# A head's query projection placed ahead of the previous group's V sums, its transposes and scores left in the next group

## The chip, the cores and the metric

The kernel runs on one core of one Trainium2 chip. TensorE (PE) multiplies matrices into PSUM, VectorE (DVE), ScalarE (ACT) and GpSimd (POOL) work beside it, and POOL and SyncE (SP) issue transfers. Each engine runs its own list of instructions in order, and the lists meet only at semaphores. The metric is the device time of one execution in microseconds (us).

## The reference, cut to what matters

Four times a block of 128 tokens passes a PEER layer, a retrieval of experts by product keys (two layers, two blocks of tokens). For each of 8 heads the query of a token is scored against two lists of 128 keys, the best 16 sums are kept, and 16 rows of a table u and 16 rows of a table v are gathered for each token.

```python
q = (xt @ w_q).reshape(t, PEER_HEADS, 2, PEER_HALF)
s = jnp.einsum("thpd,hpnd->thpn", q, sub_keys).astype(jnp.float32)
s1, i1 = lax.top_k(s[:, :, 0], PEER_TOPK)
s2, i2 = lax.top_k(s[:, :, 1], PEER_TOPK)
...
top_s, pos = lax.top_k(cand, PEER_TOPK)
...
g = jax.nn.softmax(top_s, axis=-1).astype(xn.dtype)
...
u = jnp.take(u_tab, ic, axis=0)
a = jnp.einsum("cd,chkd->chk", xc, u)
w = gc * jax.nn.gelu(a, approximate=False)
vv = jnp.take(v_tab, ic, axis=0)
return jnp.einsum("chk,chkd->cd", w, vv)
```

Around it stand a short convolution or a forgetting attention, an attention into 256 memory tokens, and norms.

## The kernel before

The retrieval is cut into 64 groups: 4 phases (`ph`, one for each layer and block of tokens) of 16 groups (`g`), and a group is 8 of the 16 experts of a head, for 128 tokens. So two groups serve one head. A group q needs 8 gathers of u rows and 8 of v rows, 0.5 MB each, which POOL issues in one round, v and u in turn: v rows of group q into `v_ring`, u rows of group q+1 into `u_ring`. A v gather waits until its slot of the ring was used by the group before (`v_added`, counted by PE's V sums).

In a group DVE forms 8 dot products of u rows with the token (`dots`, L998). ACT makes `gelus` of them, multiplies by the head's gates and writes seven diagonal matrices (`diag`, L596). PE adds `diag` times `v_ring` into `acc`: 14 matmuls (L783; 28 rows of the trace), "the V sums" below. The eighth row is added by DVE (L1025).

All other work is a list of steps. `make_schedule` writes by hand which step stands in which group (`side[ph, g]`), and every engine walks the same list: PE does the side steps of a group and then its V sums; ACT does a group's gelu and diagonals, then the side steps, then the exponential of the gates; DVE mixes the parts of a head's selection with the dot products of a group.

One such step is `("route", ph, h)`, the selection of head h. On PE it is
- the query projection (`tokens_out`, L753): 8 matmuls of 128x256, weights from a ring of five 1 MB pieces that SP loads; 16 rows of the trace,
- a wait for ACT's copy of the query to `q_rows` (L690), and two transposes (L880) into the same PSUM bank,
- a wait for ACT's copy of these to `pq` (L692), and two score matmuls against the keys (L885; 4 rows of the trace).

DVE then selects (L1251 to L1324), which ends in the row numbers `idx_all` and the `gates`. Small results of PE go through four PSUM banks in turn (`place_tiles`: the bank that was used longest ago). The transposes and the scores lie in the bank of their query. PE counts each finished tile in one semaphore, which other engines wait for:

```python
def done(ins):
    ins.then_inc(tile_filled, 1)
def filled(eng, key):
    eng.wait_ge(tile_filled, TILE[key] + 1)
```

Of the kernel before, what the change touches and what calls it, by code (L numbers as in the profile page):

```python
# [91 lines left out]
def make_schedule():  # L92

    def attn(ph, *ks):
        return [("attn", ph, k) for k in ks]

    def out(ph, *cols):
        return [("out", ph, i) for i in cols]  # L100

    def conv(c, *parts):
        return [("in", c, int(p[1]), p[0]) for p in parts]

    def rms(*step):
        return ("rms", step)


    chunk0 = [*conv(0, "b0"), ("mem_k", 0), *conv(0, "u1"), ("in_q",), ("mem_v", 0), *attn(0, 0), *conv(0, "c1"),
              *attn(0, 1), *conv(0, "b1"), *attn(0, 2), *conv(0, "u2"), *attn(0, 3), *conv(0, "c2"), ("keys", 0),  # L110
              *conv(0, "b2"), *out(0, 0, 1, 2, 3)]
    chunk1 = [*conv(1, "b0", "u1", "c1"), *attn(1, 0), *conv(1, "b1"), *attn(1, 1), *conv(1, "u2"), *attn(1, 2, 3)]
    pe_start = [("consts",), rms("xnorm", 0), ("xnorm", 0), *conv(0, "u0"), rms("xnorm", 1), ("xnorm", 1),
                *conv(1, "u0"), rms("mem_rows", 0, 0), ("mem_rows", 0, 0),
                *conv(0, "c0"), rms("mem_rows", 0, 1), ("mem_rows", 0, 1), *chunk0, *conv(1, "c0"),
                rms("ffn", 0), ("ffn", 0), ("route", 0, 0), *chunk1]
    start = [("consts",), rms("xnorm", 0), ("xnorm", 0), rms("xnorm", 1), ("xnorm", 1), rms("mem_rows", 0, 0),
             *conv(0, "u0"), ("mem_rows", 0, 0), rms("mem_rows", 0, 1), *conv(1, "u0"), ("mem_rows", 0, 1),
             *conv(0, "c0"), *chunk0, rms("ffn", 0), ("ffn", 0), *conv(1, "c0"), ("route", 0, 0),
             *chunk1]  # L120
    side = {(ph, g): [] for ph in range(PHASES) for g in range(GROUPS)}

    side[0, 0] += [*conv(1, "c2", "b2"), ("route", 0, 1), *out(1, 0, 1)]
    side[0, 1] += [*out(1, 2, 3), rms("ffn", 1)]
    side[0, 2] += [("ffn", 1)]
    side[0, 5] += [("mem_rows", 1, 0)]
    side[0, 7] += [("mem_rows", 1, 1)]
    side[0, 1][0:0] = [("route", 0, 2)]
    for h in range(3, HEADS):
        side[0, 2 * h - 4] += [("route", 0, h)]  # L130
    for h in range(HEADS):
        side[0, (3, 5, 7, 9, 11, 12, 13, 14)[h]] += [("route", 1, h)]
    side[0, 4] += [rms("mem_rows", 1, 0)]
    side[0, 6] += [rms("mem_rows", 1, 1)]
    side[0, 12] += [("mem_k", 1)]
    side[0, 13] += [("mem_v", 1)]
    side[0, 14] += [("keys", 1)]
    for ph in (2, 3):
        c = ph - 2
        mix = {g: side[ph - 1, g] for g in range(GROUPS)}  # L140
        mix[0] += [rms("norm", c)]
        mix[1] += [("norm", c), ("k", c, 0), ("k", c, 1), ("k", c, 2)]
        mix[2] += [("v", c, 0), ("v", c, 1), ("v", c, 2), ("forget", c)]
        mix[3] += [("qf", c, 0), ("qf", c, 1), ("qf", c, 2), ("qf", c, 3)]
        mix[4] += attn(ph, 0, 1, 2)
        mix[5] += attn(ph, 3, 4)
        mix[6] += attn(ph, 5, 6)
        mix[7] += attn(ph, 7, 8)
        mix[8] += attn(ph, 9) + out(ph, 0, 1, 2, 3) + [rms("ffn", ph)]
        mix[9] += [("ffn", ph)]  # L150
    for h in range(7):
        side[1, 9 + h] += [("route", 2, h)]
        side[2, 9 + h] += [("route", 3, h)]
    side[2, 0] += [("route", 2, 7)]
    side[3, 0] += [("route", 3, 7), ("final", 0)]
    return pe_start, start, side


# [8 lines left out]
def step_tiles(step):  # L167
# [26 lines left out]
               ([("y", ph, k - 2)] if k >= 2 else [])  # L194
    if kind == "ffn":
        return [("fT", step[1], i) for i in range(2)]
    if kind == "route":
        return [("q", *step[1:]), ("qT", *step[1:]), ("sc", *step[1:])]
    return []


# [5 lines left out]
def place_tiles():  # L207

    bank, turn, last = {}, {}, [-1] * NT_START
    count = [0] * NT_START  # L210
    for n, t in enumerate(TILES):
        if t[0] in ("qT", "sc"):
            bank[t], turn[t] = bank["q", t[1], t[2]], turn["q", t[1], t[2]]
            continue
        open_banks = range(NT_START if n < TILE["fT", 0, 0] else NT)
        b = min(open_banks, key=lambda i: last[i])
        bank[t], turn[t] = b, count[b]
        last[b] = n
        count[b] += 1
    return bank, turn, count  # L220


# [2 lines left out]

NOW = [("route", 0, 0), ("route", 0, 1)]
ROUTES = [s[1:] for s in STEPS if s[0] == "route"]
LAST_ROUTE = {ph: [r for r in ROUTES if r[0] == ph][-1] for ph in range(PHASES)}


# [31 lines left out]
def trunk(nc, x, mem, g_mix, w_in_a, conv_w, w_in_b, w_out, g_mem, w_mem_kv, g_kv, w_kv, b_f, g_ffn,  # L262
# [27 lines left out]
    with ExitStack() as ctx:  # L290
# [120 lines left out]
        def bank(key):  # L411
            return banks[BANK[key]]

        def filled(eng, key):
            eng.wait_ge(tile_filled, TILE[key] + 1)
# [158 lines left out]
        def _(act):  # L574
# [28 lines left out]
            def copy_tile(key, dst, src):  # L603
                filled(act, key)
                empties(act.activation(dst, src, ACT.Copy), key)  # L605

            def side(step):
# [42 lines left out]
                elif kind == "attn":  # L650
# [30 lines left out]
                    if k >= 2:  # L681
                        key = ("y", ph, k - 2)
                        if ph >= 2 and k == 2:
                            filled(act, ("out", ph - 2, 3))
                        copy_tile(key, yT[:, pairs[k - 2], P * c:P * c + P], bank(key)[:, 0:P])
                elif kind == "route":
                    _, ph, h = step
                    n = ROUTES.index((ph, h))
                    filled(act, ("q", ph, h))
                    act.activation(q_rows[:, :], bank(("q", ph, h))[:, 0:PC], ACT.Copy).then_inc(q_copied, 1)  # L690
                    filled(act, ("qT", ph, h))
                    act.activation(pq[:, :, :],  # L692
                                   bank(("qT", ph, h))[:, PC:2 * PC].rearrange("p (a b) -> p a b", a=2), ACT.Copy)\
                       .then_inc(pq_made, 1)
# [37 lines left out]
        def _(pe):  # L732
# [55 lines left out]
            def side(step):  # L788
# [74 lines left out]
                elif kind == "ffn":  # L863
                    ph = step[1]
                    pe.wait_ge(xffn_made, ph + 1)
                    for i in range(2):
                        transposes(("fT", ph, i), [xffn[:, ph % 2, P * k:P * k + P] for k in range(4 * i, 4 * i + 4)])
                elif kind == "route":
                    _, ph, h = step
                    n = ROUTES.index((ph, h))  # L870
                    if h == [r[1] for r in ROUTES if r[0] == ph][0]:
                        for i in range(2):
                            emptied(pe, ("fT", ph, i))
                        for i in range(4):
                            emptied(pe, ("key", ph // 2, i))
                    tokens_out(("q", ph, h), lambda k: fT[:, ph % 2, k, :])
                    t = same_bank(("qT", ph, h))[:, PC:2 * PC]
                    pe.wait_ge(q_copied, n + 1)
                    for a in range(2):
# [510 lines left out]
```

## Time and profile before

| | |
|---|---|
| three runs, us | 1922.97, 1927.51, 1930.43 (median 1927.51) |
| the profiled execution, us | 1909.85, its span 1908.1 |
| busy, share of the span | PE 72%, DVE 56%, POOL 53%, ACT 25% |
| HBM traffic | 617.17 MB read, 324 GB/s with what is written, over the span |
| TensorE's mean granted clock | 0.849 of full speed |

Times in the trace are us from the start of the span. A busy share is a mean over stages with different limits, so no engine's share alone says what sets the time. PE's rows have modelled ends; the moments at which a waiting engine starts are recorded.

### The profile page before, as it was taken

What the parts mean: (1) busy time and instruction counts of PE and PEld (TensorE: products, weight loads), DVE (VectorE), ACT (ScalarE), POOL (GpSimd) and SP (SyncE); (2) the same over time, 40 slices, a digit from 0 to 9 for tenths busy, and PEclk for the clock granted to TensorE, in tenths of its full rate; (3) what the DMA queues carried; (4) which work ended last, traced back from release to release, by engine and by line L of the source; (5) the groups of instructions that cost most, each with busy time, mean ns of one, the idle gap of its engine ahead of it and who ended that gap; (6) DMA issues with size and microseconds to landing.
All of it is one profiled execution on the core that took longest, in us unless ns stands there. A gap on an engine that the chain in (4) does not pass through costs nothing.

```text
span 1908.1 us, 15617 instructions
## 1 busy us (share of the span) xinstructions
PE 1378.9 (72%) x4542; PEld 795.2 (42%) x4542; DVE 1068.4 (56%) x2535; ACT 469.4 (25%) x1420; POOL 1003.9 (53%) x1035
## 2 busy tenths in 40 slices
PE   8988756766785687789576888868765766667663
PEld 7876433433452455335333465434433332222221
DVE  3264857756754532555575835344765766444445
ACT  0212222322322212331322322233222222111111
POOL 0025556556455453555554653446655557666664
PEclk9999878878888787879787897879977878888888
DMA  9439988789789898789988999679998789999997
GB/s 335 140 134 333 333 300 322 287 317 335 278 331 396 307 356 320 286 306 389 398 311 309 383 397 335 253 288 345 390 350 313 286 302 377 371 369 371 369 367 289
DMA packets 224520, 619.21 MB, mean 325 GB/s; under 512 B 18945, under 2 KB 90683, under 8 KB 224443
## 3 DMA queue, kind: packets, MB, share of 16 engines
q0 software_dynamic: 147456, 536.94, 74.0%
q1 hardware_dynamic: 76987, 81.36, 13.0%
q8 instruction: 35, 0.57, 0.1%
q14 instruction: 42, 0.34, 0.1%
HBM read 617.17 MB, written 1.05 MB: 324 GB/s over the span
## 4 chain that ended last, share of the span: by engine, by line
PE 34%; issue 16%; DVE 16%; another core or an unknown queue 15%; POOL 10%; ACT 7%; DMA 2%; SPq 0%; DVEq 0%; ACTq 0%; POOLq 0%
PE tile L753 14%; PE acc L783 13%; DVE u_ring L998 8%; POOL v_ring L535 5%; POOL u_ring L535 5%; ACT diag L596 3%; ACT gelus L590 2%; PE tile L885 1%; DMA u_ring<-in_peer_u_dram,idx_all 1%; PE tile L912 1%; PE tile L880 1%; PE tile L775 1%; PE tile L916 1%; ACT L582 1%
## 5 line engine op out<-in xcount | busy, mean ns | idle before, releaser
L783 PE MATMUL acc<-v_ring,diag 128*128 128x512 f32 x1764 | 865.5, 648 | 137.3 <-issue 65.0
L535 POOL DMA_INDIRECT v_ring<-in_peer_v_dram,idx_all x512 | 502.7, 982 | 593.2 <-PE acc L783 384.5
L998 DVE CUSTOM_DVE_ANT_0 u_ring<-u_ring,xf 128x1024 f32<-128x1024 f32 x512 | 610.1, 1213 | 195.0 <-DMA u_ring<-in_peer_u_dram,idx_all 179.1
L535 POOL DMA_INDIRECT u_ring<-in_peer_u_dram,idx_all x512 | 499.5, 976 | 296.6 <-issue 146.1
L783 PEld LDWEIGHTS acc<-v_ring,diag 128*128 128x128 f32 x1764 | 362.3, 211 | 611.4 <-issue 607.8
L880 PE MATMUL tile<-ident,q_rows 128*128 128x128 f32 x64 | 20.3, 416 | 234.8 <-ACT q_rows L690 185.2
L1251 DVE MAX8 topv<-tile 128x8 f32<-128x128 f32 x64 | 15.9, 290 | 229.9 <-PE tile L885 193.5
L596 ACT ACTIVATE diag<-ident,gelus 128x128 f32<-128x128 f32 x441 | 135.8, 388 | 2.1
L582 ACT ACTIVATE gelus<-dots 128x8 f32<-128x8 f32 x64 | 13.3, 208 | 458.4 <-issue 289.5
L753 PE MATMUL tile<-w_ring,fT 128*128 128x256 f32 x480 | 110.1, 383 | 6.4 <-issue 5.3
L880 PEld LDWEIGHTS tile<-ident,q_rows 128*128 128x128 f32 x64 | 8.6, 189 | 247.6 <-ACT q_rows L690 194.0
L753 PEld LDWEIGHTS tile<-w_ring,fT 128*128 128x128 f32 x480 | 91.8, 192 | 30.2 <-issue 17.7
L590 ACT ACTIVATE gelus<-gelus,gates 128x1 f32<-128x1 f32 x512 | 102.0, 281 | 5.8 <-remote 2.5
L753 PE MATMUL tile<-hT,w_ring 128*128 128x128 f32 (+1 forms) x544 | 78.8, 308 | 32.3 <-issue 31.0
L1025 DVE SCALAR_TENSOR_TENSOR xres<-v_ring,gelus,xres 128x1024 f32<-128x1024 f32 x71 | 91.2, 1285 | 14.4 <-DMA v_ring<-in_peer_v_dram,idx_all 13.0
L753 PEld LDWEIGHTS tile<-hT,w_ring 128*128 128x128 f32 x544 | 74.5, 215 | 37.7 <-issue 34.5
L700 ACT ACTIVATE gexp<-best,gstat 128x16 f32<-128x16 f32 x32 | 9.8, 307 | 271.4 <-issue 137.7
L690 ACT ACTIVATE q_rows<-tile 128x256 f32<-128x256 f32 x32 | 12.3, 384 | 220.6 <-remote 194.4
L1224 DVE TENSOR_SCALAR prob<-tile,csum 128x128 f32<-128x128 f32 (+1 forms) x24 | 8.9, 412 | 95.4 <-PE tile L916 49.3
L753 PE MATMUL tile<-w_ring,yT 128*128 128x256 f32 x224 | 53.4, 399 | 7.1 <-ACT yT L605 4.3
L582 ACT ACT_TABLE_LOAD x45 | 57.7, 1283 | 0.8
L753 PEld LDWEIGHTS tile<-w_ring,yT 128*128 128x128 f32 x224 | 44.8, 202 | 14.7 <-issue 8.2
(167 smaller groups left out, 1101.7 us busy)
## 6 DMA issues: line engine op xcount, KB each, us to landing
w_ring<-in_peer_wq_dram SPq DMA_DIRECT2D x23, 1024.0 KB
w_ring<-in_w_out_dram SPq DMA_DIRECT2D x12, 1024.0 KB
w_ring<-in_w_kv_dram SPq DMA_DIRECT2D x12, 1024.0 KB
u_ring<-in_peer_u_dram,idx_all POOLq DMA_INDIRECT x512
v_ring<-in_peer_v_dram,idx_all POOLq DMA_INDIRECT x512
w_ring<-in_w_in_b_dram SPq DMA_DIRECT2D x8, 1024.0 KB
u_ring<-in_w_in_a_dram SPq DMA_DIRECT2D x4, 1024.0 KB, 12.1
w_ring<-in_w_mem_kv_dram SPq DMA_DIRECT2D x4, 1024.0 KB
```

The lines of the kernel that those rows point to most:

```text
L535: pool.indirect_dma_start(ring[:, s, :], None, rows_[:, :], bass.IndirectOffsetOnAxis(idx_all[:, col:col + 1], 0), element_offset=(ph // 2 ...
L582: act.activation(gelus[:, par * G:par * G + G], dots[:, par * G:par * G + G], ACT.Gelu)\
L590: act.activation(gelus[:, par * G + s:par * G + s + 1], gelus[:, par * G + s:par * G + s + 1], ACT.Copy, scale=gate[:, col + s:col + s + 1 ...
L596: act.activation(diag[:, par * G + s, :], ident[:, :], ACT.Copy, scale=gelus[:, par * G + s:par * G + s + 1]).then_inc(diag_made, 1)
L753: ins = pe.matmul(out_ap, lhs(k), rhs(k), start=(k == 0), stop=(k == KD - 1))
L775: ins = pe.transpose(t[:, P * i:P * i + P], b, ident[:, :])
L783: ins = pe.matmul(acc[:, 512 * n:512 * n + 512], diag[:, par * G + s, :], v_ring[:, s, 512 * n:512 * n + 512], start=(first and s == 0), s ...
L880: ins = pe.transpose(t[:, P * a:P * a + P], q_rows[:, P * a:P * a + P], ident[:, :])
L885: ins = pe.matmul(t[:, NKEY * a:NKEY * a + NKEY], pq[:, a, :], keysT[:, 2 * h + a, :], start=True, stop=True)
L912: ins = pe.matmul(t[:, hh, 0:width], q, keys, start=True, stop=not fox)
L998: dve.tensor_tensor_reduce(u_ring[:, s, :], u_ring[:, s, :], xf[:, :], 1.0, 0.0, ALU.mult, ALU.add, dots[:, par * G + s:par * G + s + 1])\
L1025: dve.scalar_tensor_tensor(out=row, in0=v_ring[:, s, :], scalar=gelus[:, par * G + s:par * G + s + 1], in1=row, op0=ALU.mult, op1=ALU.add) ...
```

## The change

The step `route` is split in two. `("query", ph, h)` is the projection on PE and the copy to `q_rows` on ACT. `("route", ph, h)` keeps the transposes, the copy to `pq`, the scores and, on DVE, the selection. For 28 of 32 heads the route stays in its group but moves to the front of the group's side steps, and the query moves to the end of the side steps of the group before, that is right in front of that group's V sums on PE. For (0,1) the query stands at the front of the first group and the route stays where it was; for (0,0), (2,0) and (3,0) both stay together. The bank of a query is kept out of the rotation until its scores are placed. The order of the heads, DVE's and POOL's lists and the order of the weight pieces stay as they were.

```diff
+    def queried(steps):
+        return [x for s in steps for x in ([("query", *s[1:]), s] if s[0] == "route" else [s])]
+
+    pe_start, start = queried(pe_start), queried(start)
+    side[0, 0][0:0] = [("query", 0, 1)]
+    for key in list(side):
+        for step in [s for s in side[key] if s[0] == "route" and s != ("route", 0, 1)]:
+            at = side[key].index(step)
+            ffn = ("ffn", step[1])
+            if step[1:] == (1, 0) or ffn not in side[key]:
+                side[key].remove(step)
+                side[key][0:0] = [step]
+                side[group_before(*key)].append(("query", *step[1:]))
+            else:
+                side[key][at:at] = [("query", *step[1:])]
...
+    held = set()
     for n, t in enumerate(TILES):
         if t[0] in ("qT", "sc"):
-            bank[t], turn[t] = bank["q", t[1], t[2]], turn["q", t[1], t[2]]
+            b = bank[t] = bank["q", t[1], t[2]]
+            turn[t] = turn["q", t[1], t[2]]
+            last[b] = n
+            if t[0] == "sc":
+                held.remove(b)
             continue
-        open_banks = range(NT_START if n < TILE["fT", 0, 0] else NT)
+        open_banks = [i for i in range(NT_START if n < TILE["fT", 0, 0] else NT) if i not in held]
...
+                elif kind == "query":
+                    _, ph, h = step
+                    filled(act, ("q", ph, h))
+                    act.activation(q_rows[:, :], bank(("q", ph, h))[:, 0:PC], ACT.Copy).then_inc(q_copied, 1)
                 elif kind == "route":
                     _, ph, h = step
-                    n = ROUTES.index((ph, h))
-                    filled(act, ("q", ph, h))
-                    act.activation(q_rows[:, :], bank(("q", ph, h))[:, 0:PC], ACT.Copy).then_inc(q_copied, 1)
                     filled(act, ("qT", ph, h))
...
+                elif kind == "query":
+                    _, ph, h = step
+                    if h == [r[1] for r in ROUTES if r[0] == ph][0]:
+                        for i in range(2):
+                            emptied(pe, ("fT", ph, i))
+                    tokens_out(("q", ph, h), lambda k: fT[:, ph % 2, k, :])
                 elif kind == "route":
                     _, ph, h = step
                     n = ROUTES.index((ph, h))
                     if h == [r[1] for r in ROUTES if r[0] == ph][0]:
-                        for i in range(2):
-                            emptied(pe, ("fT", ph, i))
                         for i in range(4):
                             emptied(pe, ("key", ph // 2, i))
-                    tokens_out(("q", ph, h), lambda k: fT[:, ph % 2, k, :])
```

PE's list before, in groups (1,11) and (1,12), where heads 2 and 3 of phase 2 are routed: the V sums of (1,11) (`acc`), then the whole route of head 3, then the V sums of (1,12).

```order
L880 MATMUL tile<-ident,q_rows 128x128 x2
L885 MATMUL tile<-keysT,pq 128x128 x2
L783 MATMUL acc<-v_ring,diag 128x512 x14
L753 MATMUL tile<-w_ring,fT 128x256 x8
L880 MATMUL tile<-ident,q_rows 128x128 x2
L885 MATMUL tile<-keysT,pq 128x128 x2
L783 MATMUL acc<-v_ring,diag 128x512 x14
```

The same place of the changed kernel (its lines are numbered some 29 higher):

```order
L909 MATMUL tile<-ident,q_rows 128x128 x2
L914 MATMUL tile<-keysT,pq 128x128 x2
L779 MATMUL tile<-w_ring,fT 128x256 x8
L809 MATMUL acc<-v_ring,diag 128x512 x14
L909 MATMUL tile<-ident,q_rows 128x128 x2
L914 MATMUL tile<-keysT,pq 128x128 x2
L779 MATMUL tile<-w_ring,fT 128x256 x8
L809 MATMUL acc<-v_ring,diag 128x512 x14
```

The projection went from behind the V sums of a group to in front of them, and now follows the scores of the head before; the transposes come directly behind V sums.

ACT's list before, from the diagonals of group (1,12) to those of (1,13): copies of query and transposes of one head, then the exponential for its gates.

```order
L596 ACTIVATE diag<-ident,gelus 128x128 x7
L690 ACTIVATE q_rows<-tile 128x256
L692 ACTIVATE pq<-tile 128x256
L700 ACT_TABLE_LOAD
L700 ACTIVATE gexp,gstat<-best,gstat 128x16
L582 ACT_TABLE_LOAD
L582 ACTIVATE gelus<-dots 128x8
```

The same place of the changed kernel:

```order
L621 ACTIVATE diag<-ident,gelus 128x128 x7
L718 ACTIVATE pq<-tile 128x256
L714 ACTIVATE q_rows<-tile 128x256
L726 ACT_TABLE_LOAD
L726 ACTIVATE gexp,gstat<-best,gstat 128x16
L607 ACT_TABLE_LOAD
L607 ACTIVATE gelus<-dots 128x8
```

The two copies changed places: the first now belongs to the head whose gates follow, the second to the next head.

## Rows read from the trace of the kernel before

**Rows 1.** Waits: engine, line, waited for: us in total, times, longest.

```profile
POOL v_ring L535 <- PE acc L783: 384.5, 82, 17.7
...
ACT q_rows L690 <- remote: 194.4, 27, 9.3
...
PE tile L880 <- ACT q_rows L690: 185.2, 22, 11.9
```

**Rows 2.** Timeline of PE, groups (1,11) and (1,12): start, us, work, [idle before, releaser].

```profile
952.85 14.48 PE L783 MATMUL acc<-v_ring,diag 128*128 128x512 f32 x28
967.17 3.62 PE L753 MATMUL tile<-w_ring,fT 128*128 128x256 f32 x16
979.74 0.69 PE L880 MATMUL tile<-ident,q_rows 128*128 128x128 f32 x2 [8.95 <-ACT q_rows L690]
980.90 1.22 PE L885 MATMUL tile<-keysT,pq 128*128 128x128 f32 x4 [0.47 <-ACT pq L692]
981.91 4.59 PE L783 MATMUL acc<-v_ring,diag 128*128 128x512 f32 x7
```

**Rows 3.** Timeline of ACT, the same stretch.

```profile
968.03 2.16 ACT L596 ACTIVATE diag<-ident,gelus 128x128 f32<-128x128 f32 x7
979.30 0.38 ACT L690 ACTIVATE q_rows<-tile 128x256 f32<-128x256 f32 x1 [9.11 <-remote]
980.46 0.38 ACT L692 ACTIVATE pq<-tile 128x256 f32<-128x256 f32 x1 [0.78 <-PE tile L880]
```

**Rows 4.** Timeline of DVE, where it starts head 2's selection.

```profile
953.10 0.50 DVE L1251 MAX8 topv<-tile 128x8 f32<-128x128 f32 x2 [10.61 <-PE tile L885]
```

**Rows 5.** Timeline of POOL: first and last of a round of 16 issues, first of the next.

```profile
956.74 0.94 POOL L535 DMA_INDIRECT v_ring<-in_peer_v_dram,idx_all  x1 [8.87 <-PE acc L783]
...
975.91 0.94 POOL L535 DMA_INDIRECT u_ring<-in_peer_u_dram,idx_all  x1 [0.30 <-issue]
985.49 0.94 POOL L535 DMA_INDIRECT v_ring<-in_peer_v_dram,idx_all  x1 [8.64 <-PE acc L783]
```

**Rows 6.** Windows of 2 us: busy of PE, PEld, DVE, ACT, POOL; PEclk; DMA share; GB/s.

```profile
956.00:958.00 2.00, 2.00 (x4) 0.86 (x3) 2.00 (x7) 0.00 (x0) 0.95 (x2) 0.63 0.01 4
...
972.00:974.00 2.00, 0.00 (x0) 0.00 (x0) 0.00 (x0) 0.00 (x0) 1.52 (x2) 1.00 1.02 416
...
976.00:978.00 2.00, 0.00 (x0) 0.00 (x0) 0.00 (x0) 0.00 (x0) 0.85 (x1) 0.50 1.03 414
```

**Rows 7.** Timeline of PE, groups (1,9) and (1,10).

```profile
886.38 5.08 PE L753 MATMUL tile<-w_ring,fT 128*128 128x256 f32 x16 [2.67 <-issue]
891.93 0.44 PE L880 MATMUL tile<-ident,q_rows 128*128 128x128 f32 x2 [0.47 <-ACT q_rows L690]
...
906.19 3.62 PE L753 MATMUL tile<-w_ring,fT 128*128 128x256 f32 x16
921.66 0.69 PE L880 MATMUL tile<-ident,q_rows 128*128 128x128 f32 x2 [11.85 <-ACT q_rows L690]
```

**Rows 8.** Timeline of PE, groups (1,15) and (2,0).

```profile
1062.20 14.42 PE L783 MATMUL acc<-v_ring,diag 128*128 128x512 f32 x28
1076.46 3.62 PE L753 MATMUL tile<-w_ring,fT 128*128 128x256 f32 x16
1082.97 0.44 PE L880 MATMUL tile<-ident,q_rows 128*128 128x128 f32 x2 [2.90 <-issue]
...
1084.90 1.92 PE L783 MATMUL acc<-v_ring,diag 128*128 128x512 f32 x2
```

**Rows 9.** Windows of one group each: columns as in the windows above.

```profile
909.00:938.00 29.00, 16.68 (x42) 8.21 (x41) 20.50 (x56) 8.48 (x27) 15.73 (x17) 0.76 1.03 403
...
1053.00:1076.00 23.00, 19.40 (x51) 10.18 (x50) 20.03 (x56) 8.14 (x25) 15.99 (x17) 0.85 1.00 378
```

**Rows 10.** Timelines of POOL and PE in an attention of phase 2.

```profile
765.48 0.94 POOL L535 DMA_INDIRECT v_ring<-in_peer_v_dram,idx_all  x1 [11.47 <-DVE dots L998]
...
776.47 0.49 PE L916 MATMUL tile<-tri,logf 128*128 128x128 f32 x2
777.02 0.48 PE L912 MATMUL tile<-kv_buf,qT 64*128 64x128 f32 x2
```

More of the change, by code:

```diff
@@ L196, in step_tiles @@
         return [("fT", step[1], i) for i in range(2)]
+    if kind == "query":
+        return [("q", *step[1:])]
     if kind == "route":
-        return [("q", *step[1:]), ("qT", *step[1:]), ("sc", *step[1:])]
+        return [("qT", *step[1:]), ("sc", *step[1:])]
     return []
@@ L219, in place_tiles @@
         count[b] += 1
+        if t[0] == "q":
+            held.add(b)
     return bank, turn, count
@@ L227 @@
 ROUTES = [s[1:] for s in STEPS if s[0] == "route"]
+assert ROUTES == [s[1:] for s in STEPS if s[0] == "query"]
 LAST_ROUTE = {ph: [r for r in ROUTES if r[0] == ph][-1] for ph in range(PHASES)}
```

## The prediction, made before the changed kernel had run

> **What bounds the kernel now.** I read the waits first, then the timelines of one steady group, then the transfer rate in windows of 2 us. Of the waits, three belong to one cycle: POOL waits 384.5 us for V sums before it may refill `v_ring`, ACT 194.4 us for something "remote" before it copies a query, and PE 185.2 us, in 22 waits of 8.4 us, for that copy [rows 1]. So there are 22 groups in which PE stands still for a query that it made itself, and nearly all that the change can give or cost lies there.
>
> In such a group the V sums start at 952.85, and the next ones at 981.91: a period of 29.06 us [rows 2]. In between, POOL's round starts at 956.74, 3.89 us after the V sums, and its last issue ends at 976.85 [rows 5]. The V sums end at 967.33 and the projection at 970.79 by its rows [rows 2]; ACT's diagonals end at 970.19 [rows 3]. Yet ACT copies the query only at 979.30 [rows 3], 2.45 us after POOL's last issue. Then come 0.44 us to the transposes, 0.72 to `pq`, 0.44 to the scores, and about 1 us to the V sums [rows 2, 3]. The cycle is thus V sums, 3.9, round of issues, 20.1, release of the query, 2.45, then 2.6 of small steps.
>
> The strange link is the release of the query, 8.5 us behind its last row. PE isn't still at work on it: there is no PE row at 972 to 974, nor at 976 to 978, and the granted clock goes from 1.00 to 0.50 between them [rows 6]. What is full in that time is the transfers: 416 and 414 GB/s, share over 1.0, where they were drained (4 GB/s) at 956 to 958 [rows 6]. In the group whose query ended at 909.81, where the traffic never drained (403 GB/s over the whole group), PE waited 11.85 us [rows 7, 9]. I take it that PE's count of a finished tile reaches ACT late when it is made deep in a round of gathers. It isn't always so: at 1080.08 a query ended under such traffic and its transposes followed at 1082.97, and there V sums followed V sums in 22.70 us [rows 8].
>
> **The change, part by part.** Taken from in front of the V sums are the wait for the query's release, ACT's copy and the transposes behind it: 980.46 less 979.30, 1.16 us, if the release of the transposes takes over the query's late place [rows 3]. Put in front of the V sums is the projection. Its price is 3.62 us with TensorE at full clock, 5.08 in the dearest row [rows 2, 7]; both ends stay for the range, and I take 3.62, since PE idles only about 3 us ahead of it in my forecast, and after its idling from 970.79 the clock still stood at 1.00 at 972 to 974 [rows 6]. Nothing else grows in the steady groups: the instructions on ACT are the same two copies in the other order, and the query's copy for the next head (0.38) lies in time that ACT idles before the exponential.
>
> What decides is when the new first link is released. The transposes now stand right behind the V sums, so they end at 967.33 + 0.44 = 967.77 (0.44 is the warm row) [rows 2, 8]. That is 11.0 us into POOL's round [rows 5]. The projection's end lay 14.1 us into it. In an attention, a head counted at 776.96 was answered by the next row at 777.02, 11.5 us into a round that began at 765.48 [rows 10]; against that stands the late one of 909.81, in the traffic that hadn't drained. Bounds of this release: nothing late at all, and late until 2.45 us behind POOL's round.
>
> With a prompt release ACT copies `pq` when its diagonals are done, 970.19; the scores start at 970.19 + 0.44 and take 0.7 to 1.2, the projection 3.62, and the V sums start at about 975.2 instead of 981.91, 6.7 us earlier. That would be a period of 22.4. The transfers allow less: a group moves 16 gathers and a weight piece, 8.39 + 1.05 = 9.44 MB, which is 23.4 us at the 403 GB/s of one group and 25.0 at the 378 of another [rows 9]. I take 24.5, a gain of 4.5.
>
> With a late release `pq` starts at 979.30, where the query's copy started. Scores come at 979.74 and take 1.0 to 1.2, then the projection with 3.62 to 5.08, so the V sums start at 984.4 to 986.0: 2.5 to 4.1 later, say 3.3.
>
> A short period keeps the transfers full, and full transfers make releases late; a late group lets them drain. So I expect a mixture, prompt in three groups of four: (3 x 4.5 - 3.3)/4 = 2.55 us per group, times 22 is 56 us. From the profiled 1909.85 this makes 1854. That execution lay 0.9% below the median of the three runs, so on their scale 1927.5 less 57 gives 1870.
>
> DVE's selection is not late by this: it started at 953.10 on the scores, and the diagonals of the next group followed at 968.03, 15 us later [rows 3, 4], while the V sums that need them waited till 981.91. In a period of 24.5 this chain still ends before its V sums; with the 9 us that it ends early now it can also stand some us of a late release of the scores.
>
> **Small parts.** At the start the projection of head 1 moves ahead of two other projections; a few us for the first round of gathers, once. In two groups with the memory projections PE is busy anyway, so that 3.62 in front of the V sums costs up to 7 us in all, and the removed wait returns about as much. The projection of the first head of phase 1 waits for DVE's copies of transposed tokens before the V sums of its group, but these need dot products from the same DVE stretch. Held bank: between the query and its scores PE makes only V sums, in `acc`, so that no tile waits for a bank. Weight pieces are freed earlier, in the same order. I set all of these to nothing, within 10 us either way.
>
> **Rivals.** (1) The release of the transposes is as late as the query's was, in nearly all groups: then 22 x 3.3 = 73 us are lost, 2000. For it: the 11.85 us wait, whose query was done no later in its round than the transposes would be now. Against it: the attention row, and the three us by which the transposes lie ahead of the old place. It decides from the point where more than 4.5/(4.5 + 3.3), 58%, of the groups are late; three in four late make 22 x 1.35 = 30, 1957.
>
> (2) The gain is given back: half of the groups late, 22 x 0.6 = 13 us gained, 1914, or a little more late, 1927. The wait then stands in front of `pq` instead of `q_rows`.
>
> (3) All releases prompt: 22 x 4.5 = 99, 1829, with the transfers as the bound, and POOL waiting little.
>
> (4) The projection's rows end too early, and PE truly works until 979.3. Then it would put 979.30 - 967.17 = 12.1 us in front of the V sums for 1.16 taken away; 11 us in each of 22 groups, some 2165. The Trainium skill, Perfetto Trace Analysis, section "Summary: the profiler window per engine type", says that TensorE's reported end is worked out from the size and is a model. Against this reading stand the clock that fell to 0.50 by 976 [rows 6], and a projection whose rows ended at 891.46 and whose transposes, with the copy between, followed at 891.93 [rows 7]. I keep it at 3 in 100.
>
> **How the numbers follow.** Forecast, mixture with a gain of 27 to 99 us (1829 to 1900): 0.52, its centre 1870. Given back (1900 to 1937): 0.20, of which the larger part within 0.5% of 1927.5, that is 1918 to 1937. Three in four late or thereabouts (1937 to 1962): 0.10. Late nearly everywhere (1962 to 2010): 0.15. The long projection: 0.03. A measurement of this kernel can tell about 0.5% from no change. Faster by more than that: 0.52 and a third of the second case, 0.58. Within: 0.14. Slower: 0.28. The range runs from 1835 to 1965 and leaves out the last two cases and a tip of the first; the forecast's own range is 1829 to 1900.
>
> **What would show it.** Right: `pq` starts within 1 us of the end of ACT's diagonals in most groups, the waits of ACT for "remote" (194) and of PE for `q_rows` (185) mostly vanish, V sums follow each other in 23 to 26 us, the traffic of a routed group shows 370 to 400 GB/s, and POOL's 384 us of waiting fall by 50 or more. Wrong: ACT's wait moves to `pq`, ending about 2.4 us behind POOL's last issue, PE waits for `pq` with 8 us at a time, and V sums follow in 32 to 33 us. The fourth rival would show as V sums that start 10 us or more behind the first projection row.

## The result

The changed kernel takes 1801.66 us (median of 10 runs, 1789.92 to 1820.46) where the kernel before takes 1923.67 (10 runs): a ratio of 0.9358, 95% interval 0.9321 to 0.9394. That is 6.4% faster. The forecast was 1870 us, with a range of 1835 to 1965; the direction was right, and the gain was a little over twice what was forecast. Medians here are of all executions, while a ratio and its interval leave out those in a slower state that the chip shows now and then, so the two need not agree exactly. The profiled execution has a span of 1790.1 us against 1908.1, 118 us less.

The waits of the changed kernel, in the columns of [rows 1]. Its lines are numbered 24 to 29 higher:

```profile
POOL v_ring L560 <- PE acc L809: 274.4, 75, 17.5
...
ACT q_rows L714 <- remote: 217.6, 20, 13.4
...
PE tile L914 <- ACT pq L718: 53.9, 13, 8.2
```

POOL waits 110 us less for V sums. PE's 185 us for the query's copy are down to 0.6; in their place PE waits 53.9 us for `pq`, which ACT copies when its diagonals are done. ACT's wait for "remote", the late release of the projection, is still there, and even longer: 217.6 us. It has not become shorter; in the steady groups it now passes while PE makes V sums.

The timeline of PE, then of ACT and of POOL, in one steady group of the changed kernel, to be read beside [rows 2], [rows 3] and [rows 5]:

```profile
880.28 12.18 PE L809 MATMUL acc<-v_ring,diag 128*128 128x512 f32 x28
892.29 0.38 PE L909 MATMUL tile<-ident,q_rows 128*128 128x128 f32 x2
898.57 1.22 PE L914 MATMUL tile<-keysT,pq 128*128 128x128 f32 x4 [5.90 <-ACT pq L718]
899.59 4.72 PE L779 MATMUL tile<-w_ring,fT 128*128 128x256 f32 x16
904.14 8.32 PE L809 MATMUL acc<-v_ring,diag 128*128 128x512 f32 x19
```

```profile
885.06 0.38 ACT L714 ACTIVATE q_rows<-tile 128x256 f32<-128x256 f32 x1 [10.38 <-remote]
...
896.10 2.15 ACT L621 ACTIVATE diag<-ident,gelus 128x128 f32<-128x128 f32 x7
898.16 0.36 ACT L718 ACTIVATE pq<-tile 128x256 f32<-128x256 f32 x1
908.27 0.38 ACT L714 ACTIVATE q_rows<-tile 128x256 f32<-128x256 f32 x1 [9.75 <-remote]
```

```profile
885.35 0.94 POOL L560 DMA_INDIRECT v_ring<-in_peer_v_dram,idx_all  x1 [3.05 <-PE acc L809]
...
905.19 0.94 POOL L560 DMA_INDIRECT u_ring<-in_peer_u_dram,idx_all  x1 [0.30 <-issue]
908.57 0.94 POOL L560 DMA_INDIRECT v_ring<-in_peer_v_dram,idx_all  x1 [2.45 <-PE acc L809]
```

V sums follow V sums in 23.86 us (880.28 to 904.14), where they took 29.06. The transposes end at 892.67, 7.3 us into POOL's round, and ACT copies `pq` in the moment its diagonals are done, with no idle time: 898.16. The projection in front of the V sums costs 4.72 us. It ends at 904.31, and its copy still comes at 908.27, 2.1 us behind POOL's last issue, beside the V sums. POOL itself waits 2.45 us for the first V sum, and its next round starts 23.22 us after this one.

Windows of two groups of the changed kernel, in the columns of [rows 9]:

```profile
885.00:908.00 23.00, 17.10 (x49) 9.87 (x48) 18.20 (x53) 7.57 (x22) 16.20 (x16) 0.85 1.03 401
908.00:931.00 23.00, 17.21 (x50) 9.97 (x49) 18.75 (x52) 7.58 (x22) 15.49 (x16) 0.85 1.03 402
```

The transfers never drain: share 1.03, 401 GB/s.

By the starts of ACT's gelu rows, the 18 groups from (0,4) to (0,12), (1,11) to (2,0) and (2,11) to (3,0) took 228.2, 138.3 and 144.8 us before, and take 190.9, 118.7 and 112.4 now: 89.3 us less, 5.0 in each. The stretch (0,12) to (1,0), with the memory projections, is 9.2 shorter, the groups (1,9), (1,10), (2,9) and (2,10) 10.1 together. From (1,0) to (1,9), where no step moved, the two executions differ by 12.1; a later execution of the changed kernel (`after_again`) took there just as long as the kernel before (274.4), so that difference is one between executions.

### The profile page after: what moved, and what is told of

Same layout as the page of the kernel before. It is cut to its first block, busy times and chain, and to the rows that moved or that the text cites. A ratio compares the mean times of both kernels' runs of the same rounds, so it can differ in the third digit from the quotient of the medians.

```text
span 1790.1 us, 15617 instructions
## 1 busy us (share of the span) xinstructions
PE 1375.8 (77%) x4542; PEld 810.6 (45%) x4542; DVE 1079.7 (60%) x2535; ACT 466.0 (26%) x1420; POOL 997.3 (56%) x1035
## 4 chain that ended last, share of the span: by engine, by line
PE 37%; POOL 16%; issue 14%; another core or an unknown queue 12%; DMA 10%; DVE 8%; ACT 3%; SPq 0%; DVEq 0%; POOLq 0%; ACTq 0%
PE acc L809 16%; PE tile L779 15%; POOL v_ring L560 8%; POOL u_ring L560 8%; DMA u_ring<-in_peer_u_dram,idx_all 7%; DVE u_ring L1027 4%; DMA v_ring<-in_peer_v_dram,idx_all 2%; PE tile L941 1%; DMA w_ring<-in_peer_wq_dram 1%; PE tile L801 1%; ACT diag L621 1%; PE tile L945 1%; PE xf L779 1%; ACT gelus L615 1%
## 5 line engine op out<-in xcount | busy, mean ns | idle before, releaser
L809 PE MATMUL acc<-v_ring,diag 128*128 128x512 f32 x1764 | 835.5, 630 | 140.4 <-issue 80.0
L560 POOL DMA_INDIRECT v_ring<-in_peer_v_dram,idx_all x512 | 494.0, 965 | 478.8 <-PE acc L809 274.4
L809 PEld LDWEIGHTS acc<-v_ring,diag 128*128 128x128 f32 x1764 | 349.4, 202 | 598.6 <-issue 586.7
L779 PE MATMUL tile<-w_ring,fT 128*128 128x256 f32 x480 | 146.8, 474 | 15.7 <-DMA w_ring<-in_peer_wq_dram 7.0
L779 PEld LDWEIGHTS tile<-w_ring,fT 128*128 128x128 f32 x480 | 117.2, 250 | 39.2 <-issue 13.3
L914 PE MATMUL tile<-keysT,pq 128*128 128x128 f32 x128 | 32.8, 399 | 124.2 <-issue 70.3
L714 ACT ACTIVATE q_rows<-tile 128x256 f32<-128x256 f32 x32 | 12.2, 382 | 282.2 <-remote 217.6
L914 PEld LDWEIGHTS tile<-keysT,pq 128*128 128x128 f32 x128 | 24.5, 270 | 131.8 <-issue 74.9
L1165 DVE TENSOR_TENSOR xres<-xres,tile 128x256 f32<-128x256 f32 x14 | 5.6, 419 | 62.6 <-remote 33.7
L1027 DVE DVE_READ_ACCUMULATOR2_ANT dots<- 128x1 f32 x512 | 42.0, 82 | 0.0
```

Of the source, the lines that this page charges most:

```text
L560: pool.indirect_dma_start(ring[:, s, :], None, rows_[:, :], bass.IndirectOffsetOnAxis(idx_all[:, col:col + 1], 0), element_offset=(ph // 2 ...
L779: ins = pe.matmul(out_ap, lhs(k), rhs(k), start=(k == 0), stop=(k == KD - 1))
L809: ins = pe.matmul(acc[:, 512 * n:512 * n + 512], diag[:, par * G + s, :], v_ring[:, s, 512 * n:512 * n + 512], start=(first and s == 0), s ...
L914: ins = pe.matmul(t[:, NKEY * a:NKEY * a + NKEY], pq[:, a, :], keysT[:, 2 * h + a, :], start=True, stop=True)
L1027: dve.tensor_tensor_reduce(u_ring[:, s, :], u_ring[:, s, :], xf[:, :], 1.0, 0.0, ALU.mult, ALU.add, dots[:, par * G + s:par * G + s + 1])\
```

## The experiments

The kernel before took between 1876 and 1930 us as the median of the several sets, so each ratio is to the kernel before of the same set.

**The projection behind the V sums, the transposes behind the projection (e1).** The order is V sums, projection of head h+1, transposes and scores of head h. The transposes so come later in POOL's round, and the projection stands behind the V sums again.

```diff
+    for key in side:
+        steps = side[key]
+        if steps and steps[-1][0] == "query" and steps[-1][1:] != (1, 0) and steps[0][0] == "route":
+            steps[:] = [steps[-1]] + steps[:-1]
     return pe_start, start, side
```

(ACT does the copy to `pq` before the copy to `q_rows` where both stand in a group.) What was expected:

> The changed kernel with each projection moved behind the V sums again, but ahead of the transposes of the head before it: V sums, projection of head h+1, transposes and scores of head h, V sums. The transposes so end about 4 us later, some 14 us into POOL's round of gathers, where the projection ended in the kernel before. Theory A (a tile counted late in POOL's round is released only about 2.4 us behind the round's last issue, whatever the tile): the copy to pq comes 2 to 3 us behind POOL's last issue, V sums follow each other in 28 to 29 us, 1880 to 1925 us. Theory B (what is released late is the projection, wherever it stands; transposes are released at once): pq is copied when ACT's diagonals are done, V sums follow in 23 to 24 us, 1795 to 1820 us.

Measured: 1868.55 us, ratio 0.9912 (0.9875 to 0.9950). PE, then POOL's last issue, then ACT:

```profile
949.68 13.75 PE L815 MATMUL acc<-v_ring,diag 128*128 128x512 f32 x28
963.27 3.62 PE L785 MATMUL tile<-w_ring,fT 128*128 128x256 f32 x16
966.72 0.38 PE L915 MATMUL tile<-ident,q_rows 128*128 128x128 f32 x2
976.51 1.22 PE L920 MATMUL tile<-keysT,pq 128*128 128x128 f32 x4 [9.41 <-ACT pq L722]
977.52 2.76 PE L815 MATMUL acc<-v_ring,diag 128*128 128x512 f32 x3
```

```profile
972.78 0.94 POOL L564 DMA_INDIRECT u_ring<-in_peer_u_dram,idx_all  x1 [0.30 <-issue]
```

```profile
976.07 0.38 ACT L722 ACTIVATE pq<-tile 128x256 f32<-128x256 f32 x1 [9.01 <-remote]
976.35 0.38 ACT L718 ACTIVATE q_rows<-tile 128x256 f32<-128x256 f32 x1
```

The same two transposes, 13.7 us into the round (which began at 953.40) and not 7.3, are released 9 us late, 2.35 us behind POOL's last issue. The period is 27.84 us. The release is that of theory A, the time and the period lie just under its 1880 and 28 us: in the steady groups what counts is the place in the round, not the tile. Nearly the whole gain is gone; what stays is about the 1.16 us per group of the query's copy and its transposes.

The place is not all of it. In group (0,13), one with memory projections, the transposes ended at 527.22, again 13.7 us into a round without a pause (it began at 513.52), and `pq` was copied at 527.26. In the group of a phase's first routed head, (1,9) and (2,9), it was copied as promptly. Why these counts came at once is not shown.

**Half of the transfers (e2 on the kernel before, e3 on the changed one).** Each gather takes 2 KB of a row and not 4 KB, of other rows; POOL issues as many.

```diff
-    u_rows = peer_u.rearrange("l n d -> (l n) d")
-    v_rows = peer_v.rearrange("l n d -> (l n) d")
+    u_rows = peer_u.rearrange("l n (a d) -> (l n a) d", a=2)
+    v_rows = peer_v.rearrange("l n (a d) -> (l n a) d", a=2)
...
-                    ring[:, s, :], None, rows_[:, :],
+                    ring[:, s, D // 2 * (q % 2):D // 2 * (q % 2) + D // 2], None, rows_[:, :],
```

> The kernel before, with every gather taking half a row (2 KB for each token in place of 4 KB, other rows of the tables; POOL issues as many gathers, and dot products and V sums work on half old data). So the transfers carry half, and POOL's work stays. Theory A1 (PE's count of a finished tile is held up by full transfers): the copy of the query follows the projection within 1 us, the period falls from 29 to some 25 us or less (3.9 + about 10.5 to the V sums' end + 3.6 + 2.6, or POOL's 20.1 + 4), 1790 to 1840 us. Theory A2 (it is held up by POOL's issuing itself, whatever is moved): the copy still comes 2 to 3 us behind POOL's last issue, the period stays at 27 to 29 us, 1870 to 1925 us.

> The changed kernel with the same half gathers. Theory A1 (full transfers are what sets its steady groups and what delays counts): the groups fall from 23.2 us to POOL's pace, 20.1 us and about 1 us until it is let on, or to what PE needs, about 21 us; 1730 to 1765 us. Theory A2 (POOL's issues and the 2.4 to 3 us behind them are the cycle): 23 us as it is, 1790 to 1805 us.

Measured: e2 1861.84 us, ratio 0.9803 (0.9733 to 0.9872). Windows of 2 us of e2, where PE stands still behind a projection, then POOL's last issue, PE and ACT there:

```profile
974.00:976.00 2.00, 0.00 (x0) 0.00 (x0) 0.00 (x0) 0.00 (x0) 1.53 (x2) 0.50 0.72 186
976.00:978.00 2.00, 0.00 (x0) 0.00 (x0) 0.00 (x0) 0.00 (x0) 0.95 (x1) 0.50 0.69 221
```

```profile
976.14 0.95 POOL L535 DMA_INDIRECT u_ring<-in_peer_u_dram,idx_all  x1 [0.30 <-issue]
```

```profile
966.43 3.62 PE L753 MATMUL tile<-w_ring,fT 128*128 128x256 f32 x16
979.63 0.69 PE L880 MATMUL tile<-ident,q_rows 128*128 128x128 f32 x2 [9.58 <-ACT q_rows L690]
```

```profile
979.19 0.39 ACT L690 ACTIVATE q_rows<-tile 128x256 f32<-128x256 f32 x1 [6.96 <-remote]
```

With the transfers at 0.7 of their time and 186 to 221 GB/s, the copy comes 2.1 us behind POOL's last issue (976.14 + 0.95), as it did with 414 GB/s. It is not so everywhere: in four of the seven groups from (1,10) to (2,0) the copy came before POOL's last issue had ended (in two of them in the kernel before), but in none within 1 us of the projection, as theory A1 has it. So full transfers, to which the prediction put the lateness, are not needed for it; that they add to it is not excluded. The time, too, lies between the two theories.

e3 took 1765.08 us, ratio 0.9402 (0.9193 to 0.9612). Its groups from (1,11) to (2,0) took 21.8 to 23.6 us, 113.5 in all against 118.7 in the changed kernel, about 1 us less each; the two other stretches took 195.0 and 112.8 against 190.9 and 112.4, no less. Inconclusive between its two theories. It has one late release of the moved transposes: in group (0,5) they ended at 282.34, 25.9 us into a stream of 32 issues without a pause, and `pq` was copied only at 296.50, though ACT's diagonals were done 10 us before.

**POOL waits for the projection (e6), on the kernel before.** One wait is added to POOL's list, in front of the 13th gather.

```diff
                 for s in range(G):
+                    if s == 6 and q >= 4 and divmod(q, GROUPS) in SIDE:
+                        for step in SIDE[divmod(q, GROUPS)]:
+                            if step[0] == "route" and step[2]:
+                                filled(pool, ("q", *step[1:]))
                     gather_v(q, s)
```

> The kernel before, with one wait added to POOL: ahead of the 13th of the 16 gathers of a round, in groups with a route of head 1 or higher, POOL waits until the projection of that head is counted. The projection ends 13.5 to 14 us into the round and the 13th issue would start at 14.9. Theory A2 (POOL's stream of issues holds PE's counts, and lets them go some 2.4 us after it stops): the count comes about 2.5 us after the 12th issue's end, 17 to 18 us into the round and not at 22.5; the copy of the query follows it, V sums start 4 to 5 us earlier, the period of 29 us falls to 25 to 26, 1790 to 1830 us if the kernel before takes 1890. Theory A1 (full transfers, or something else that ends by itself, holds the counts): POOL stands until the transfers have drained, its last four gathers are late, and the period stays at 29 or grows to 31; 1890 to 1950 us.

Measured: 1815.91 us (four runs, 1785.66 to 1825.10) against 1929.60, by the medians 0.941, without an interval. POOL, ACT and PE, and the window of 2 us in which the count came, in the columns of [rows 6]:

```profile
938.47 0.94 POOL L535 DMA_INDIRECT u_ring<-in_peer_u_dram,idx_all  x1 [0.30 <-issue]
941.69 0.94 POOL L535 DMA_INDIRECT v_ring<-in_peer_v_dram,idx_all  x1 [2.28 <-remote]
```

```profile
941.46 0.38 ACT L694 ACTIVATE q_rows<-tile 128x256 f32<-128x256 f32 x1 [3.73 <-remote]
```

```profile
934.07 3.62 PE L757 MATMUL tile<-w_ring,fT 128*128 128x256 f32 x16
941.89 0.69 PE L884 MATMUL tile<-ident,q_rows 128*128 128x128 f32 x2 [4.21 <-ACT q_rows L694]
```

```profile
940.00:942.00 2.00, 0.11 (x1) 0.11 (x2) 0.00 (x0) 0.38 (x1) 0.31 (x1) 0.70 1.03 412
```

The projection ended at 937.69. POOL's 12th issue ended at 939.41, and 2.05 us later its count was seen, by ACT and by POOL. In the kernel before it came 2.45 us behind the 16th. The transfers had not drained when it came: 412 GB/s, share 1.03. So it is the stop of the issues, and not an end of the transfers, that let the count go. A wait that makes POOL stand 2.3 us in a routed group's round gives the kernel before nearly all that the change gives: V sums follow in 23.8 us, less than the 25 to 26 expected. Theory A2.

**POOL does something else (e7), on the kernel before.** Ten small memsets of a spare tile, each waited for by POOL alone, at the same place.

```diff
+                            if step[0] == "route" and step[2]:
+                                for _ in range(10):
+                                    pool.memset(spare[:, :], 0.0).then_inc(spared, 1)
+                                    n_spared[0] += 1
+                                    pool.wait_ge(spared, n_spared[0])
                     gather_v(q, s)
```

> The kernel before, with ten small memsets on POOL (128x128, each waited for, some 3 us in all by the 0.21 us that one takes at the start of the kernel) at the place where the run before had POOL wait for the projection's count: ahead of the 13th of 16 gathers, in groups with a route of head 1 or higher. Nobody waits for the memsets. Theory A2a (what holds PE's counts is the stream of gather issues alone; POOL may do something else): the copy of the query comes 2 to 3 us behind the 12th issue, the period falls to 24 to 25 us, some 0.94 to 0.955 of the kernel before. Theory A2b (POOL has to stand still): the memsets only make POOL's round 3 us longer, the copy comes behind its last issue, the period grows to 31 to 32, 1.03 to 1.04.

Measured: 1801.03 us, ratio 0.9539 (0.9479 to 0.9599); the unaltered changed kernel of the same set 0.9458 (0.9410 to 0.9506). POOL and ACT:

```profile
936.86 0.94 POOL L537 DMA_INDIRECT u_ring<-in_peer_u_dram,idx_all  x1 [0.30 <-issue]
937.80 2.59 POOL L574 MEMSET spare<- 128x128 f32 x10
940.91 0.95 POOL L537 DMA_INDIRECT v_ring<-in_peer_v_dram,idx_all  x1 [0.52 <-POOL spare L574]
```

```profile
940.24 0.38 ACT L700 ACTIVATE q_rows<-tile 128x256 f32<-128x256 f32 x1 [4.12 <-remote]
```

No other engine waits for these memsets, POOL's round gets 3 us longer, and the kernel is 4.6% faster. The copy comes 2.44 us behind the 12th issue, while POOL is busy with its last memsets. Theory A2a: it is the stream of gather issues that holds PE's counts, not POOL's being busy.

**What sets the groups now: the projection twice (e4), an eighth of its weights (e5).** Both on the changed kernel.

```diff
-                    tokens_out(("q", ph, h), lambda k: fT[:, ph % 2, k, :])
+                    for _ in range(2):
+                        ins = project(t[:, 0:PC], lambda k: fT[:, ph % 2, k, :], lambda k: w[:, k, :])
+                    done(ins)
```

```diff
+                if key[0] == "q":
+                    dst, src = dst[:, 0:1, :], src[:, 0:1, :]
                 sp.dma_start(dst, src).then_inc(w_landed[n % NW], 16)
```

> The changed kernel with every head's projection computed twice into the same place (the result is the same): 3.6 to 4.7 us more in front of the V sums of 26 to 28 groups. Theory A (the transfers set the steady groups, and the projection in front of the V sums lies mostly beside them): 0 to 2 us per group, 1800 to 1855 us. Theory B (the projection stands on the path from V sums to V sums): 3.6 to 4.7 us per group, 1895 to 1930 us.

> The changed kernel with an eighth of each query weight piece loaded, 0.13 MB in place of 1.05 MB; the rest of the piece in the ring is old, so the projections are of other numbers. Theory A (the transfers are full in the steady groups, about 9.4 MB at 400 GB/s in 23.2 us): 0.92 MB less is 2.3 us per group, a period of 21 us, 1740 to 1760 us. Theory B (the cycle is POOL's 20.1 us of issues and some 3 us until it is let on): the period stays at 23 us, 1790 to 1805 us.

Measured: e4 1821.80 us, ratio 0.9695 (0.9615 to 0.9776). In the stretches (0,4) to (0,12), (1,11) to (2,0) and (2,11) to (3,0) it takes 190.0, 119.4 and 117.2 us, the changed kernel 190.9, 118.7 and 112.4: a second projection of 3.6 to 4.7 us in front of the V sums of 18 groups costs 4.6 us in all. PE in e4:

```profile
908.59 12.18 PE L809 MATMUL acc<-v_ring,diag 128*128 128x512 f32 x28
920.61 0.38 PE L915 MATMUL tile<-ident,q_rows 128*128 128x128 f32 x2
926.50 1.22 PE L920 MATMUL tile<-keysT,pq 128*128 128x128 f32 x4 [5.51 <-ACT pq L718]
927.52 9.02 PE L779 MATMUL tile<-w_ring,fT 128*128 128x256 f32 x32
```

In the group shown V sums follow V sums in 27.8 us (908.59 to 936.38), in the next in 21.1; POOL's rounds begin all the same 23.2 us apart:

```profile
916.31 0.94 POOL L560 DMA_INDIRECT v_ring<-in_peer_v_dram,idx_all  x1 [2.64 <-PE acc L809]
...
939.52 0.94 POOL L560 DMA_INDIRECT v_ring<-in_peer_v_dram,idx_all  x1 [2.95 <-PE acc L809]
```

PE is not on the path there: theory A as to PE. What e4 loses, it loses at the start (18 us up to (0,4)) and in the groups (1,9), (1,10), (2,9), (2,10), 12 us.

e5 took 1780.21 us, ratio 0.9429 (0.9358 to 0.9501); the same stretches take 198.2, 118.4 and 113.5 us. The first of them takes 198.2 in another execution of the unaltered changed kernel too. So 0.92 MB less in each routed group buys nothing, theory B (1780.21 lies below its 1790 to 1805 us, in a set whose kernel before took 1887.49). What is left is that the steady groups are set by POOL's round, 20 to 21 us of issues and mostly 2.4 to 3.1 us until the first V sum's count lets the next round begin, and no longer by PE's steps. That is inferred: no run shortened POOL's round itself.

**The routes of phase 2 one group later (e8, twice).** Aimed at the long group (1,9).

```diff
-        side[1, 9 + h] += [("route", 2, h)]
+        side[1 + (h + 10) // 16, (h + 10) % 16] += [("route", 2, h)]
...
-    side[2, 0] += [("route", 2, 7)]
+    side[2, 1] += [("route", 2, 7)]
```

> The changed kernel with the routes of phase 2 one group later, so that head 0's transposes and scores too stand in the group after its projection; in the changed kernel group (1,9) does normed transposes, projection, route of head 0 and projection of head 1 in one go and takes 38.8 us. Theory A (that group is long because its chain is released step by step in front of its V sums): 4 to 8 us less there, 1793 to 1798 us. Theory B (the group is long by the norm and the copies ahead of it, and the route added to group (2,1) takes back what is saved): 1797 to 1806 us.

> The kernel with the routes of phase 2 one group later once more, beside the unaltered changed kernel: by theory A of its first run 4 to 8 us less than the changed kernel, by theory B no difference beyond 3 us.

> The changed kernel unaltered, for a comparison on the same chip as the two beside it: 0.93 to 0.945 of the kernel before.

Measured: 0.9458 (0.9384 to 0.9532) the first time; beside the unaltered changed kernel 0.9395 (0.9358 to 0.9432), 1815.40 us, against its 0.9346 (0.9308 to 0.9385), 1806.73 us. By the medians that is 9 us more, with intervals that overlap. No gain: theory A fails; whether theory B's reason is the right one was not tried.

**Stops in the attention groups (e10), on the changed kernel.** In the groups with attention steps POOL waits for the group's first logits ahead of its 11th gather, and for the first two transposed probabilities ahead of its 13th and 15th.

```diff
+                pauses = {}
+                if divmod(q, GROUPS) in SIDE and any(x[0] == "attn" for x in SIDE[divmod(q, GROUPS)]):
+                    own = [t for x in SIDE[divmod(q, GROUPS)] for t in step_tiles(x)]
+                    pauses = dict(zip((5, 6, 7), [t for t in own if t[0] == "lg"][:1] + [t for t in own if t[0] == "pT"][:2]))
                 for s in range(G):
+                    if s in pauses:
+                        filled(pool, pauses[s])
                     gather_v(q, s)
```

> The changed kernel, with POOL waiting in the groups that have attention steps too: ahead of its 11th, 13th and 15th gather it waits for the first logits and the first two transposed probabilities of the group. Theory A2 (POOL's unbroken stream holds PE's counts wherever the chain crosses from PE to another engine; in group (2,4) PE stands 8.2 us until 2.4 us behind POOL's last issue): the chains of 8 to 10 groups go on at once, 3 to 6 us less in each, 1755 to 1785 us where the changed kernel takes 1805. Rival (the last gathers come later, so dot products and V sums of these groups wait for rows): no gain or up to 20 us lost, 1800 to 1830.

> The changed kernel unaltered, for comparison with the two beside it on the same chip: 0.93 to 0.945 of the kernel before.

Measured: 1766.52 us, ratio 0.9343 (0.9297 to 0.9389), and the unaltered changed kernel of the same set 1787.51, 0.9458 (0.9410 to 0.9506). The intervals lie apart: the stops make the changed kernel about 1.2% faster. In the profiled executions the stretch (2,3) to (2,9) takes 174.6 us against 184.5, but two other executions of the unaltered changed kernel took 192.7 and 198.2 there, so this one pair says little of where the 21 us lie. The wait that it shortens is of the same kind: in group (2,4) the changed kernel's PE stood 8.16 us, until 3.2 us behind POOL's last issue (not 2.4, as the expectation has it), and what it waited for there was a count of its own. PE and POOL's last issue in the changed kernel, then PE in e10:

```profile
1121.95 0.92 PE L945 MATMUL tile<-tri,logf 128*128 128x256 f32 x4
1131.03 1.22 PE L941 MATMUL tile<-kv_buf,qT 64*128 64x256 f32 x2 [8.16 <-remote]
```

```profile
1126.92 0.94 POOL L560 DMA_INDIRECT u_ring<-in_peer_u_dram,idx_all  x1 [0.31 <-issue]
```

```profile
1129.84 0.92 PE L951 MATMUL tile<-tri,logf 128*128 128x256 f32 x4
1131.80 0.70 PE L947 MATMUL tile<-kv_buf,qT 64*128 64x256 f32 x2 [1.05 <-PE tile L951]
```

In phase 1's attention groups, (1,3) to (1,9), it gained nothing that can be told from the spread of executions.

## Why the prediction was wrong

**Right.** What bounds the kernel: the cycle of V sums, POOL's round, the late release of the projection. Removing that release from in front of the V sums is the gain. The transposes, right behind the V sums, are released in time; `pq` is copied when the diagonals are done, as forecast for a prompt group. The traffic of a routed group, 401 GB/s, is at the upper end of what was said, and POOL's waits, 110 us less, are as said. The fourth rival is refuted: the V sums start right behind the projection's rows while its copy is 4 us away, so the rows do not end too early.

**The step that failed** is this one: "A short period keeps the transfers full, and full transfers make releases late; a late group lets them drain. So I expect a mixture, prompt in three groups of four". In none of the 18 steady groups did `pq` wait for its transposes, though the transfers were full in the two whose windows are shown (share 1.03). So what happened is the third rival's condition, all releases prompt, which had 1829 us, the edge of the forecast's own range, and no chance of its own. Full transfers are not what makes a release late: e2 has late ones with half the bytes, and in e6 the count came under full transfers. What holds the count in the steady groups is POOL's unbroken stream of gather issues, and it catches counts that are made late in the round: transposes that ended 3.8 to 10 us into it were let go in time, the same transposes at 13.7 to 14.4 us were not (e1), and a stop of POOL lets the count go some 2 us later (e6, e7). The row that I took for evidence against it, the late count of 909.81, lay 11.4 us into its round.

**Partly luck**: the place of the transposes. The prediction put them 11.0 us into POOL's round, close to that late count. They came 3.8 to 10 us into it, 7.3 in the group shown, for two reasons that it had not counted. The V sums ahead of them took 12.0 us up to the next row and not 14.3 (the granted clock stood at 1.00, the higher of its two levels, at 880 to 884, right behind a projection, and at 0.50, the lower, at 953 to 957, behind a wait for the query's copy), and POOL's round began 5.1 us behind the start of the V sums and not 3.9. Whether transposes at 11.0 us would have been let go in time no run shows.

**A term that was mis-sized**: the bound of a prompt group. I took 24.5 us from 9.44 MB at 378 to 403 GB/s, a gain of 4.5. The 18 groups gave 5.0 on average, and the group shown has a period of 23.9. By e4 and e5 the bound is POOL's round of 20 to 21 us and 2.4 to 3.1 us until it is let on; e5 shows that the weight's bytes are not what it waits for. So these 18 groups gave 89 us and not 46 (18 x 2.55): 35 of the 43 us more are the late groups that did not come (18 x 1.95), 8 the mis-sized bound; the stretches with memory projections and first heads, which I had set to nothing, gave some 19.

**The projection in front of the V sums** cost 4.72 us in the row shown, between the 3.62 that I took and the upper end, 5.08. It didn't matter: e4 puts it there twice, for 4.6 us in 18 groups.

**Wrong in what would show it**: ACT's wait for "remote" was to vanish, and grew from 194 to 218 us. The projection is still released behind POOL's round. In the steady groups it has only become a wait that nobody else waits for.

## What to carry to other kernels

Where an engine waits long for a result whose rows ended long ago, look at what the release coincides with; here it lay 2 to 3 us behind the end of another engine's work, group after group, and a stop in that other engine's stream tests the link in one run. A step that is released late can be put where nothing waits for its release, and a step whose release is waited for early in the round; or the stream can be broken at the moment in which the count is made, which gave nearly as much without moving a step. An unbroken queue of issues is not free just because its own waits are long.

## What the runs showed of the hardware

In the steady groups a stream of indirect gathers from GpSimd, one each 1.24 us, held back most of TensorE's semaphore counts that were made 11.4 us or more after it began; the moved transposes, counted up to 10 us into it, were not waited for. In the groups shown the late counts came out 2.0 to 3.2 us after the stream stopped, with 401 to 414 GB/s of traffic as with about 200, and also when GpSimd went on with memsets. TensorE's wait for its own count was held as well (8.16 us in group (2,4)).

The Trainium skill, Perfetto Trace Analysis, section "Summary: the profiler window per engine type", lists a semaphore's propagation as hidden from the profile, and the end of TensorE's rows as an estimate. The runs agree with the first: the delay has no row of its own and shows only as "remote" in the waits of others. They gave no sign that the second mattered here.

Open is how the counts are held. That a stop of the issuing lets them go while the transfers stay full is shown; by which path it reaches TensorE's counts was not tried. Nor is it explained why some counts got through in an unbroken stream: within 2.5 us in [rows 8], at once in group (0,13) of e1, and at once for the projection that ended at 891.46 in [rows 7], 14.8 us into a stream that had begun at 876.66. Every execution on record has a span and a granted clock from the profiler; whether the counts are late without it was not tried.
